# NSA's q projected first, tile by tile as x arrives; a 64-column narrow projection; the compressed branch third

**Profiler page.** One profiled execution on the slowest core, in us unless ns is written; L12 is line 12 of the kernel. 1 busy time (PEld: TensorE's weight loads), 2 busy tenths in 40 slices (PEclk: granted clock), 3 DMA queues, 4 the chain that ended last, 5 costly groups with the idle time before them and its releaser, 6 DMA issues.

```text
span 977.0 us, 12185 instructions
## 1 busy us (share of the span) xinstructions
PE 958.5 (98%) x4625; PEld 794.5 (81%) x4625; DVE 559.8 (57%) x1063; ACT 426.2 (44%) x770; POOL 209.8 (21%) x250
## 2 busy tenths in 40 slices
PE   6999999999999999999999999999999999999998
PEld 5787877788888888888888888888888888888887
DVE  6737787864366895546567454655655665522113
ACT  5335776754256653445777333423222322221110
POOL 3000457640001112212455220121112121100000
PEclk9999999999999999999999999999999999999999
DMA  6512110112222212222211242223222322232222
GB/s 237 219 44 86 45 44 1 43 45 86 87 89 85 87 44 87 86 87 87 81 50 44 87 172 87 87 89 123 91 87 87 121 95 86 87 117 99 87 87 86
DMA packets 13691, 86.33 MB, mean 88 GB/s; under 512 B 1473, under 2 KB 1985, under 8 KB 4289
## 3 DMA queue, kind: packets, MB, share of 16 engines
q1 hardware_dynamic: 13632, 85.55, 24.2%
HBM read 83.44 MB, written 2.10 MB: 88 GB/s over the span
## 4 chain that ended last, share of the span: by engine, by line
PE 89%; DVE 7%; ACT 2%; issue 2%; DMA 0%; SPq 0%; ACTq 0%; DVEq 0%
PE ps L1531 22%; PE ps L1533 22%; PE ps L1532 22%; PE ps L1715 10%; PE ps L1559 4%; PE ps L1672 1%; PE ps L1671 1%; PE ps L1700 1%; DVE prob_n L1232 1%; DVE wl L1013 1%; PE ps L1586 1%; DVE ptn_l L1267 1%; PE ps L1793 1%; PE ps L1795 1%; DVE prob L1232 1%
## 5 line engine op out<-in xcount | busy, mean ns | idle before, releaser
L1013 DVE TENSOR_TENSOR wl<-raw,wh 128x512 fp32r<-128x512 f32 (+2 forms) x118 | 173.5, 1475 | 136.4 <-ACT wh L701 133.8
L701 ACT ACTIVATE wh<-raw 128x2048 fp32r<-128x2048 f32 (+1 forms) x58 | 109.4, 1886 | 157.9 <-PE ps L1533 140.3
L1531 PE MATMUL ps<-aT_h,wh 128*128 128x512 f32 (+1 forms) x376 | 146.7, 390 | 0.8 <-DVE aT_l L1022 0.8
L1532 PE MATMUL ps<-aT_l,wh 128*128 128x512 f32 (+1 forms) x376 | 146.4, 389 | 0.0
L1533 PE MATMUL ps<-aT_h,wl 128*128 128x512 f32 (+1 forms) x376 | 146.4, 389 | 0.0
L1531 PE MATMUL ps<-wh,aT_h 128*128 128x512 f32 x256 | 102.0, 398 | 0.0
L1533 PE MATMUL ps<-wh,aT_l 128*128 128x512 f32 x256 | 100.0, 391 | 0.0
L1532 PE MATMUL ps<-wl,aT_h 128*128 128x512 f32 x256 | 99.8, 390 | 0.0
L1514 POOL TENSOR_TENSOR gl<-gl,rstdT 128x512 f32<-128x512 f32 x22 | 44.5, 2022 | 234.5 <-ACT gl L987 234.5
L1470 POOL TENSOR_SCALAR prob_n<-prob_n,coef 128x384 f32<-128x384 f32 (+3 forms) x64 | 67.7, 1071 | 114.6 <-DVE coef L1249 114.3
L1531 PEld LDWEIGHTS ps<-aT_h,wh 128*128 128x128 f32 (+1 forms) x376 | 70.0, 186 | 16.5 <-issue 1.0
(11 more groups left out here) (250 smaller groups left out, 1796.1 us busy)
## 6 DMA issues: line engine op xcount, KB each, us to landing
raw<-wblk SPq DMA_DIRECT2D x72, 1024.0 KB, 4.7
x<-x SPq DMA_DIRECT2D x4, 512.0 KB, 5.2
w_sb<-w SPq DMA_DIRECT2D x1, 2048.0 KB, 9.2
hid<-x SPq DMA_DIRECT2D x1, 2048.0 KB, 7.7
out<-outt SPq DMA_DIRECT2D x8, 256.0 KB, 2.0
stage<-consts SPq DMA_DIRECT2D x1, 708.5 KB, 4.7
later<-consts SPq DMA_DIRECT2D x1, 448.0 KB, 5.4
par<-params SPq DMA_DIRECT2D x1, 204.5 KB, 8.3
```

What stands on the lines that cost most here:

```text
L701: nc.scalar.activation(wh[b % 2][:, 0:n], raw[b % RING][:, 0:n], ACT.Copy).then_inc(hi_ready, 4)
L1013: ins = nc.vector.tensor_tensor(wl[b % RING][:, cols], raw[b % RING][:, cols], wh[b % 2][:, cols].bitcast(f32), ALU.subtract)
L1531: nc.tensor.matmul(dst, a_h, b_h, start=start, stop=False)
L1532: nc.tensor.matmul(dst, a_h, b_l, start=False, stop=False)
```

**Starting point.**

- time, median of 3: 976.08 us (975.51 to 976.84)
- profiled execution's own time: 978.79 us
- its span in the trace: 977.0 us
- TensorE busy (PE): 958.5 us (98%)
- VectorE busy (DVE): 559.8 us (57%)
- ScalarE busy (ACT): 426.2 us (44%)
- GpSimd busy (POOL): 209.8 us (21%)
- granted TensorE clock, mean: 0.996

**Reference program.**

```python
a = rms_norm(h, attn_norm_g)                       # x, 512 x 1024
(nq, nkv, ngate, dq, dk, dv, fq, fk, fv, ff, mg) = split(a @ w_in)
qa = rms_norm(nq.reshape(B, S, 8, 64), nsa_q_g) * scale
kv = nkv.reshape(B, S, 3, 2, 2, 64)                # compressed, selected, window
k_cmp = rms_norm(compress(kv[:, :, 0, 0], ...), nsa_k_g[0])
v_cmp = compress(kv[:, :, 0, 1], ...)              # gelu(blocks @ w1) @ w2
o_a = nsa_attention(qa, k_cmp, v_cmp, k_slc, v_slc, k_win, v_win, ngate, cmp_end)
...
h = h + merged @ w_o
h = h + conv_ffn(rms_norm(h, ffn_norm_g), ...)
```

**Patch.** q's two weight blocks become the first blocks, and `cmp` is projected third, after `small`. The first block's load is cut in four pieces and put between the loads of x. x is scaled by rstd and by the gain in one VectorE operation (the gain row is broadcast over the partitions into PSUM by a matmul with ones), transposed in eight groups (half of the features of one token tile), and split group by group; q's matmuls of a tile follow its group. `small` keeps the high and low columns side by side (64 columns), so a feature block takes two matmuls; the two halves are added when the result is transposed, by a matmul with a doubled identity. The three parts of the compression, the splits and the q transposes are put in another order.

```diff
-PROJ = {NSA: ["cmp", "small", "nq", "sw"], ...}
+PROJ = {NSA: ["nq", "small", "cmp", "sw"], ...}
...
 # loads
+            sp.dma_start(x0[:, 0, :], xv[0]).then_inc(x_in[0], 16)
+            sp.dma_start(grow[:, :]..., params[:, C_ROW:C_ROW + KD]...).then_inc(grow_in, 16)
+            first(0)
+            first(1)
+            sp.dma_start(x0[:, 1, :], xv[1]).then_inc(x_in[1], 16)
+            first(2)
+            first(3)
+            for t in (2, 3):
                 sp.dma_start(x0[:, t, :], xv[t]).then_inc(x_in[t], 16)
...
 # ScalarE
+            x_square(0)
+            split(0, 0)
+            split(0, 1)
+            x_hi(0)
+            x_square(1)
+            split(0, 2)
+            split(0, 3)
+            x_hi(1)
+            x_square(2)
+            x_hi(2)
+            x_square(3)
+            x_hi(3)
+            for piece in range(4):
+                split(1, piece)
+            for n in range(TT, 2 * TT):
+                x_hi(n)
+            split(SMALL)
+            for piece in range(4):
+                split(BI[(NSA, "cmp")], piece)
...
+                    post(m, "nq")
...
+                    split(BI[(m, "sw0")])
+                    split(BI[(m, "sw1")])
                     post_t(m, "small")
-                    split(BI[(m, "sw0")])
-                    compression(0)
-                    post(m, "nq")
-                    split(BI[(m, "sw1")])
-                    compression(1)
+                    act.wait_ge(par_in, 16)
                     act.wait_ge(gain_ready, 1)
                     post_t(m, "nq", (0, 1))
+                    compression(0)
+                    post_t(m, "nq", (2, 3))
+                    split(BI[(m, "gate0")])
+                    compression(1)
                     compression(2)
-                    split(BI[(m, "gate0")])
-                    post_t(m, "nq", (2, 3))
...
 # VectorE
+            x_sum(0)
+            x_scale(0)
+            split(0, 0)
+            x_lo(0)
+            split(0, 1)
+            x_sum(1)
+            x_scale(1)
+            split(0, 2)
+            split(0, 3)
+            x_lo(1)
+            x_sum(2)
+            x_scale(2)
+            x_lo(2)
+            x_sum(3)
+            x_scale(3)
+            x_lo(3)
+            x_scale(4)
+            split(1, 0)
+            x_lo(4)
+            x_scale(5)
+            for piece in range(1, 4):
+                split(1, piece)
+            x_lo(5)
+            x_scale(6)
+            x_scale(7)
+            x_lo(6)
+            x_lo(7)
+            split(SMALL)
+            for piece in range(4):
+                split(BI[(NSA, "cmp")], piece)
...
+                    post(m, "nq")
+                    split(BI[(m, "sw0")])
                     post(m, "cmp")
+                    split(BI[(m, "sw1")])
                     post_t(m, "small")
-                    split(BI[(m, "sw0")])
-                    post(m, "nq")
-                    split(BI[(m, "sw1")])
-                    compression(1)
                     dve.wait_ge(gain_ready, 1)
                     post_t(m, "nq", (0, 1))
+                    post_t(m, "nq", (2, 3))
+                    split(BI[(m, "gate0")])
+                    compression(1)
                     compression(2)
-                    split(BI[(m, "gate0")])
-                    post_t(m, "nq", (2, 3))
...
 # TensorE
+            def first_tiles(half):
+                b = BI[(NSA, f"nq{half}")]
...
+                for t in range(TT):
+                    key, rows, n = ("P", NSA, "nq", t), slice(t * P, t * P + P), TT * half + t
...
+                    if t == 0:
+                        for kk in range(4):
+                            pe.wait_ge(hi_ready, 4 * b + kk + 1)
+                            nc.tensor.matmul(bk[:, :], aT_h[:, 4 * half + kk, rows], h[:, kk], ...)
+                        free(pe, ("N", 0, n))
+                        for kk in range(4):
+                            nc.tensor.matmul(bk[:, :], aT_l[:, 4 * half + kk, rows], h[:, kk], ...)
+                        x_transposes(n + 1)
+                        for kk in range(4):
+                            lo_piece(b, kk)
+                            ins = nc.tensor.matmul(bk[:, :], aT_h[:, 4 * half + kk, rows], l[:, kk], ...)
+                    else:
+                        free(pe, ("N", 0, n))
+                        for kk in range(4):
+                            k = 4 * half + kk
+                            ins = passes(bk[:, :], aT_h[:, k, rows], aT_l[:, k, rows], h[:, kk], l[:, kk], ...)
+                            if kk == 1:
+                                x_transposes(n + 1)
...
+                    first_tiles(0)
+                    first_tiles(1)
...
+                    for k in range(KD):      # small
+                        if k:
+                            nc.tensor.matmul(bk[0:32, :], w[:, k, 0], aT_l[:, k], ...)
+                        ins = nc.tensor.matmul(bk[0:64, :], w[:, k]..., aT_h[:, k], ...)
...
-                    project(m, "nq", 0)
+                    project(m, "sw", 0, (0,))
                     post_t(m, "small")
-                    compression(0)
-                    project(m, "nq", 1)
-                    compression(1)
-                    project(m, "sw", 0, (0, 1, 2))
+                    project(m, "sw", 0, (1, 2))
                     post_t(m, "nq", (0,))
                     project(m, "sw", 0, (3,))
                     post_t(m, "nq", (1,))
-                    compression(2)
+                    compression(0)
                     project(m, "sw", 1, (0,))
                     post_t(m, "nq", (2,))
                     project(m, "sw", 1, (1,))
                     post_t(m, "nq", (3,))
-                    project(m, "sw", 1, (2, 3))
+                    compression(1)
+                    project(m, "sw", 1, (2,))
+                    compression(2)
+                    project(m, "sw", 1, (3,))
```

More of the change, by code:

```diff
@@ L46 @@
 C_END = C_FOXB + 8
+C_ROW = C_END
 K_ID, K_D, K_W, K_M, K_DC, K_SEL, K_VALID, K_U = 0, 128, 640, 1152, 1280, 1408, 1416, 1417
@@ L52 @@
 NSA, DIFF, FOX = 0, 1, 2
-PROJ = {NSA: ["cmp", "small", "nq", "sw"], DIFF: ["dq", "dk", "dv"], FOX: ["fq", "fk", "fv"]}
+PROJ = {NSA: ["nq", "small", "cmp", "sw"], DIFF: ["dq", "dk", "dv"], FOX: ["fq", "fk", "fv"]}
 def blocks_of(name):
     return [name] if name in ("cmp", "small") else [name + "0", name + "1"]
-BLOCKS = [(NSA, PROJ[NSA][0])]
+BLOCKS = [(NSA, b) for b in blocks_of(PROJ[NSA][0])]
 for _m in (NSA, DIFF, FOX):
@@ L267, in plan_p @@
             plan(("P", m, name, t), bank_)
-    for k in range(KD):
-        plan(("N", 0, k), (k + 6) % 8)
+    for n in range(2 * TT):
+        plan(("N", 0, n), 4 + n % 2)
     for m in (NSA, DIFF, FOX):
         if m == NSA:
+            plan_p(m, "nq")
+            plan_t(("P", m, "small", 0))
             plan(("P", m, "cmp", 0), 6)
             plan(("P", m, "cmp", 1), 7)
-            plan(("P", m, "small", 0), 3)
-            plan_p(m, "nq")
             plan_t(("ST",))
@@ L365, in build @@
         xn0 = at("xn0", [P, TT, D], f32, RA + 16 * KB)
+        grow = at("grow", [1, D], f32, RA + 48 * KB)
+        ones1 = at("ones1", [1, P], f32, RA + 52 * KB)
         q_hl = at("q_hl", [P, 8, S], f32r, RA)
@@ L377, in build @@
         biasC = at("biasC", [P, TT, 8, 32], f32r, RA + 24 * KB)
-        smT = at("smT", [32, S], f32, RX + 12 * KB)
+        smT = at("smT", [64, S], f32, RX + 12 * KB)
         gate = at("gate", [P, KD, S], f32, RA + 56 * KB)
@@ L473, in build @@
         sel = small("sel", [P, 8], f32r)
+        id2 = small("id2", [64, 32])
         kss = small("kss", [HD, 1])
@@ L493, in build @@
         xsq_a, xsq_v = sem("xsq_a"), sem("xsq_v")
-        first_lo = sem("first_lo")
+        first_in = [sem(f"first_in{n}") for n in range(4)]
+        grow_in, ones_set, gain_rows = sem("grow_in"), sem("ones_set"), sem("gain_rows")
+        piece_lo = sem("piece_lo")
+        id2_ready = sem("id2_ready")
         eps_set = sem("eps_set")
@@ L570, in bank, with small_w @@
             return ps[place[key][0]]
-        hi_order = [("N", 0, k) for k in range(KD)]
+        PIECED = [BI[(NSA, "nq0")], BI[(NSA, "nq1")], BI[(NSA, "cmp")]]
+        SMALL = BI[(NSA, "small")]
+        def small_w():
+            return wh[SMALL % 2][:, 0:KD * 64].rearrange("p (k r c) -> p k r c", r=2, c=32)
+        hi_order = [("N", 0, n) for n in range(2 * TT)]
         for m in (NSA, DIFF, FOX):
@@ L577, in build @@
                 if name == "nq":
-                    hi_order[-2:-2] = [("KCT",), ("F",)]
+                    hi_order += [("KCT",), ("F",)]
         hi_order += [("N", 1, k) for k in range(KD)]
@@ L649, in _, with first @@
             sp.dma_start(ident[:, :], consts[:, K_ID:K_ID + P]).then_inc(id_in, 16)
-            for t in range(TT):
+            def first(piece):
+                cols = slice(piece * 512, piece * 512 + 512)
+                sp.dma_start(raw[0][:, cols], wblk[0, :, cols]).then_inc(first_in[piece], 16)
```

(158 more changed lines are left out.)

**Effect.** New time over old: 1.0165, so slower.

| | before | after |
|---|---|---|
| time, median | 975.99 us (975.51 to 976.84, 4 runs) | 992.28 us (991.54 to 992.50, 4 runs) |
| ratio, 95% interval | | 1.0165 (1.0147 to 1.0182) |
| profiled execution's own time | 978.79 us | 992.18 us |
| its span | 977.0 us | 990.4 us |
| TensorE busy | 958.5 us | 967.2 us |

The kernel became 16.3 us slower. The profiled execution of before was 2.8 us over the median of its kernel, so the two traces differ by 13.4 us only; what follows explains those. Later in the span the granted clock falls to 0.50 for 3.4 us twice in the trace of before (around 149 and 179 us) and once in that of after (around 163 us); what brings these falls, and whether they are the 2.8 us, was not tested.

What follows compares the result with a forecast made beforehand. TensorE was taken to bound this stretch. Gaps up to q's end (+3 us) and the wait for ktok (+4), less the narrow projection (1.8), gave about 5 us slower: 981 us, range 975.5 to 985.5.

Steps and rivals of the forecast that it cites:

- That TensorE bounds the stretch and the change opens gaps: Start through compressed branch: TensorE busy without a gap from 15.4 us; added gaps move the end, about 5 us slower.
- Gaps up to the end of q: From the start to q's end: 3 to 4 us of TensorE gaps, q ending some 3 us later than its share.
- The ring per tile: Tiles 0 to 3: low part, next sum, rstd, scale, transposes, high part take about 4.5 us, against 3.5 of TensorE work.
- the sum: Whole change: +3 us for q's gaps, +4 for the ktok wait, -1.8 for the narrow projection, about 5 us slower.
- 4 us idle for ktok: Compressed branch: ktok comes about 7 us after the last q transpose, TensorE asks after 3, so 4 us idle.
- 1.8 us from the narrow projection: Narrow projection: 16 matmuls in place of 24, 8 fewer at 0.22 us each, saves 1.8 us.
- That even without gaps q would end 1 to 2 us earlier: Start: with no gap, q's 96 matmuls (21 us) and the transposes end only 1 to 2 us earlier than before.

**Why the prediction was wrong.**

The main cause: q's tile-by-tile start (x scaled, transposed and split in groups, q's matmuls behind each group) delayed TensorE by 7 us, and the new place of the compression's second part by 6.4 us, in a stretch where TensorE of the kernel before, once started, waited for only 1.2 us in all. With the start of before put back and q still first, the kernel took 983.29 us; with the compression's second part moved ahead of the last two q transposes, 985.18; with both, 977.73. The kernel before took 976.84 us beside them; the changed kernel took 992.28, beside 975.99.

- **That TensorE bounds the stretch and the change opens gaps** was right. It said slower by about 5 us, 975.5 to 985.5 us; the kernel is 16.3 us slower. The mechanism held, the two sizes did not. Of the 16.3 us the two traces hold 13.4, all of it lost before the first matmul of the compressed scores; what the rest is stays open.
- **Gaps up to the end of q, put at 3 to 4 us with q ending some 3 us late: the term most mis-sized.** With the whole start put back, q ended at 38.02 us; changed, at 45.02: 7.0 us. The ring per tile, the chain through VectorE, ScalarE and TensorE from one token tile to the next, was sized well (4.5 us said; 4.3 us from the second tile to the third and to the fourth). What failed is the first tile, which took 8.7 us. The prediction took its durations from rows of a start where x came ahead of all weights and TensorE had been transposing for 6 us. In the changed one ScalarE waits for the first two weight pieces until 7.5 and 9.3 us, in front of the first high part in its queue, the third piece stands behind the norm's factor (rstd) of the next tile (TensorE waits 2.06 us for it), and the matmuls run at about half pace until about 17 us. From q's first matmul to its end TensorE was idle for 4.6 us, 2.55 of them in the first tile: about 1 us more than the gaps that were said. Besides, the first tile's work kept it busy for 6.12 us, where the second tile's took 3.65; for these 2.5 us the sum had no term. The kernel before held a sign of it: the 32 transposes of its start took 6.40 us, 0.20 us each, where four later in the changed kernel take 0.36, 0.09 each. With the sums of the next tile moved ahead, the idle time fell to 1.7 us and q ended 2.9 us earlier, so the queue order is about 3 of the 7 us. Why the first matmuls are slow, and what the late pieces cost by themselves, was not separated.
- **4 us idle for ktok**, the normed key of the compressed branch, which TensorE transposes, was right: 3.97 us, for the stated reason (the split of the weight block gate0 stands ahead of the key's square and sum). **What a wait of that length does to the clock was left out.** The granted clock fell to 0.50 in it and stayed there until 99.7 us, 5.9 us behind its end. With the wait filled by matmuls that no one reads, ktok came no earlier, yet the forget gate's matmuls went from 4.43 to 2.32 us and the scores began 2.0 us earlier. The stretch cost 6.35 us, not 4: so much earlier did the scores begin with the second part moved ahead of the last two q transposes. The Trainium skill, TensorE: Matmul & The Clock Gate, "HAM oscillation — how this bites in real kernels", describes this: a wait drops the engine to half clock and the next work starts slow; this trace agrees, with 0.50 granted in the two windows behind the wait.
- **1.8 us from the narrow projection** was right as a duration: 5.55 us before (26.49 to 32.04), 3.69 after (45.02 to 48.71). With both causes undone it still did not show: 1.0007 of before (0.9997 to 1.0018). Adding the two halves while transposing costs 0.64 us more, and TensorE then waits 1.4 us in front of the gate matmuls for VectorE's norm of the last keys (`nrm`), which frees their bank, where before it went on.
- **That even without gaps q would end 1 to 2 us earlier** was not tried. An estimate from busy times gives nothing: q's first matmul is 5.1 us earlier than with the old start (10.57 against 15.64 us), but from there to the end of q TensorE is busy for 29.8 us against 22.15, and of the difference 5.2 us are left without the 2.5 us of slow work. These go to the transposes that now stand between q's matmuls.

**What to carry to other kernels.**

When work is cut finer so that an engine can start sooner, follow every engine's queue through the first piece, with arrivals as the new load order makes them: here a start 4.9 us earlier ended 7 us later. Where a short chain through other engines feeds the engine that bounds, keep large, unhurried operations (here a 2.3 us weight split) behind the chain, not in front of it. A gap of TensorE is priced with the time at the lower clock behind it, and small savings on it count only if the next wait does not take them back. The first work of a program is priced at the pace that the first rows show (here 0.20 us for a transpose), not at that of later ones.

**What the runs showed of the hardware.**

- A wait of 4 us on TensorE cost 6.35 us: its clock was at half for 5.9 us behind it. Sixteen matmuls of no use, put into the wait, gave 2 us back.
- At the start TensorE ran at about half pace though the granted-clock column reads 1.00: four 128x512 matmuls took 1.91 us at 14.97 us and 1.07 us at 32.04. The pace is therefore read from equal groups of matmuls, not from that column alone. The Trainium skill, TensorE: Matmul & The Clock Gate, "Seeing it yourself", warns that these clock events can be unreliable; these two rows agree.
